# Gates stage: in which order one eviction walks over keys and tokens

### What is the reference?

```python
top_s, top_j = lax.top_k(cand_s, PEER_TOPK)
idx = jnp.take_along_axis(cand_i, top_j, axis=-1)     # i1 * 128 + i2
gate = jax.nn.softmax(top_s, axis=-1)
...
u = u_experts[it]
act = jax.nn.gelu(jnp.einsum('td,thkd->thk', xt, u), approximate=False) * gt
return jnp.einsum('thk,thkd->td', act, v_experts[it])
```

### Which lines change?

The eviction is one ScalarE copy of 512 elements per partition. Both its access patterns are turned. Before, the walk had the token outside and the key inside: PSUM was read in order, and in `stage` the keys of one token lie 64 floats (256 bytes) apart. After it, the walk has the key outside and the four tokens inside: in `stage` four neighbouring floats are written and then the walk goes 256 bytes on, and in PSUM the four tokens of a key lie 128 floats (512 bytes) apart. The same values go to the same places.

```diff
                 act.wait_ge(S["hot_used"], n + G + 1)
-                act.activation(stage[e][:, :, bass.ds(at, G)].rearrange("p i n -> p n i"), PS[:, g, :].rearrange("p (n i) -> p n i", n=G),
+                act.activation(stage[e][:, :, bass.ds(at, G)], PS[:, g, :].rearrange("p (n i) -> p i n", n=G),
                                ACT.Copy).then_inc(S["table_ready"], 1)
```

### What does the profiler show before the change?

One profiled execution on the slowest core, in us unless ns is written; L12 is line 12 of the kernel. 1 busy time (PEld: TensorE's weight loads), 2 busy tenths in 40 slices (PEclk: granted clock), 3 DMA queues, 4 the chain that ended last, 5 costly groups with the idle time before them and its releaser, 6 DMA issues.

```text
span 2445.4 us, 34976 instructions
## 1 busy us (share of the span) xinstructions
PE 2142.5 (88%) x12419; PEld 1876.3 (77%) x12419; DVE 1635.9 (67%) x3217; ACT 840.4 (34%) x1532; POOL 878.3 (36%) x708
## 2 busy tenths in 40 slices
PE   8897898878898898056669999999999999999997
PEld 7795587656674898045559999899999998898896
DVE  0523244423324599988658888888888888888888
ACT  2313233322223111079923333333333333333333
POOL 0001010000000000010057777667777766676672
PEclk9998899989999899589979999999999999999998
DMA  6311222134341000023499999999999999999994
GB/s 225 114 44 51 69 87 77 45 126 135 107 181 46 26 1 2 0 103 137 172 343 357 367 370 356 361 368 355 371 367 358 366 367 348 370 365 352 364 361 180
DMA packets 193494, 537.67 MB, mean 220 GB/s; under 512 B 19797, under 2 KB 76410, under 8 KB 191610
## 3 DMA queue, kind: packets, MB, share of 16 engines
q1 hardware_dynamic: 119376, 267.53, 30.7%
q0 software_dynamic: 73728, 268.47, 28.6%
q10 hardware_dynamic: 298, 0.55, 0.1%
HBM read 505.35 MB, written 31.15 MB: 219 GB/s over the span
## 4 chain that ended last, share of the span: by engine, by line
PE 45%; DMA 5%; issue 3%; DVE 2%; ACT 1%; SPq 0%; ACTq 0%; DVEq 0%; POOLq 0%; POOL 0%
PE PS L2106 19%; PE PS L2118 19%; PE PS L2095 4%; DMA u<-in_u_experts 3%; PE PS L1878 3%; ACT first L1898 1%; DMA vraw<-in_v_experts 1%; DMA gates<-stage 1%; DVE vacc L2169 0%; DVE v_l L2196 0%; DVE rows L2155 0%; DVE first L1861 0%; DVE yo L2182 0%; DVE yo L2186 0%; ACT uT_h L2041 0%
## 5 line engine op out<-in xcount | busy, mean ns | idle before, releaser
L2021 POOL DMA_INDIRECT rows<-in_u_experts,eidx x256 | 425.7, 1663 | 247.8 <-POOLq L160 167.0
L2106 PE MATMUL PS<-h_hi,uT_h 128*128 128x384 f32 x1024 | 355.2, 347 | 0.0
L2106 PE MATMUL PS<-h_hi,uT_l 128*128 128x384 f32 x1024 | 344.7, 337 | 0.0
L2106 PE MATMUL PS<-h_lo,uT_h 128*128 128x384 f32 x1024 | 343.6, 336 | 0.0
L2169 DVE SCALAR_TENSOR_TENSOR vacc<-rows,egate,vacc 128x1024 f32<-128x1024 f32 x254 | 329.6, 1298 | 2.2
L2155 DVE SCALAR_TENSOR_TENSOR rows<-rows,htok 128x1024 f32<-128x1024 f32 x256 | 310.0, 1215 | 6.6 <-DMA rows<-in_u_experts,eidx 6.5
L2145 DVE TENSOR_TENSOR uT_l<-PS,uT_h 128x512 fp32r<-128x512 f32 x256 | 177.2, 692 | 201.0 <-ACT uT_h L2041 201.0
L2118 PE MATMUL PS<-v_h,a_h 128*128 128x512 f32 x768 | 310.8, 405 | 0.0
L2118 PE MATMUL PS<-v_l,a_h 128*128 128x512 f32 x768 | 300.0, 391 | 0.0
L2021 POOL DMA_INDIRECT rows<-in_v_experts,eidx x256 | 271.7, 1061 | 59.0 <-issue 43.6
L2041 ACT ACTIVATE uT_h<-PS 128x512 fp32r<-128x512 f32 x256 | 153.5, 599 | 365.6 <-PE PS L2095 365.6
(11 more groups left out here) (342 smaller groups left out, 3717.9 us busy)
## 6 DMA issues: line engine op xcount, KB each, us to landing
u<-in_u_experts SPq DMA_DIRECT2D x128, 512.0 KB, 8.2
vraw<-in_v_experts SPq DMA_DIRECT2D x128, 512.0 KB, 5.8
gates<-stage SPq DMA_DIRECT2D x6, 4096.0 KB, 11.4
gt<-gates SPq DMA_DIRECT2D x32, 768.0 KB, 9.3
wada_b<-in_w_ada SPq DMA_DIRECT2D x16, 1024.0 KB, 5.1
wada<-in_w_ada SPq DMA_DIRECT2D x8, 1024.0 KB, 11.9
kc<-in_cache_sb_k SPq DMA_DIRECT2D x8, 1024.0 KB, 7.6
vc<-in_cache_sb_v SPq DMA_DIRECT2D x8, 1024.0 KB, 5.4
```

Source lines behind the costliest of these rows:

```text
L2021: pool.indirect_dma_start(out=rows[n % R][:], out_offset=None, in_=A["u_experts" if kind == "u" else "v_experts"][0], in_offset=bass.Indir ...
L2106: mm = pe.matmul(PS[:, 1, 0:DN], uT[q % 2][w][:, k, :], h[m][:, k, :], start=k == 0 and (w, m) == PASSES[0], stop=k == KD - 1 and (w, m) = ...
```

### What were the times without the change?

| | us |
|---|---|
| median of 3 runs | 2451.96 (2449.65 to 2453.88) |
| the profiled execution | 2447.22 |
| its span in the profile | 2445.4 |
| gates phase, first mark to last eviction | 1043.58 to 1217.28 |
| busy in 1150 to 1200: PE / DVE / ACT / POOL | 33.02 / 41.63 / 50.00 / 0.00 |
| granted TensorE clock in 1150 to 1200 | 1.00 |
| eviction, L1905, x96: min / median / max | 1.025 / 1.277 / 1.305 |
| weighing, L1898, x288: min / median / max | 0.363 / 0.597 / 0.660 |

### What happened to the run time?

New time over old: 0.989, so faster.

| | before | after |
|---|---|---|
| median, runs taken side by side | 2450.81 us (2447.07 to 2453.88, 4 runs) | 2424.78 us (2423.00 to 2432.45, 4 runs) |
| ratio, 95% interval | | 0.989 (0.987 to 0.991) |
| the profiled execution / its span | 2447.22 / 2445.4 us | 2425.51 / 2423.8 us |
| first to last eviction, by their starts | 1055.53 to 1216.26, 160.73 us | 1054.97 to 1191.36, 136.39 us |
| a group (that stretch over 95) | 1.692 us | 1.436 us |

A forecast was written before the change was run, and what follows sets the result against it. The prediction took ScalarE to pace the gates stage, then the round from weighing over TensorE to eviction: 1.69 - 1.45 = 0.24 us x 95 = 23 us saved, giving 2429 us, range 2418 to 2455.

The forecast's parts named there:

- ScalarE sets the pace of the stage, and the stage lies on the path to the end: Gates stage: ScalarE busy all 50.00 us of 1150 to 1200, 1.69 us a group; nearly all of a saving reaches the end.
- The scattered writes cost 0.42 us an eviction, the scattered reads nothing: Eviction in the gates stage: 1.02 us against a plain 0.60; writes 256 bytes apart cost the difference, reads 512 apart nothing.
- a slower kernel: Evictions: scattered PSUM reads cost three slots an element against two for scattered writes; 40 us more, 2492 us; chance of slower 0.20.
- no change: Evictions: scattered reads cost just two slots, as the scattered writes do; kernel within 0.2%, chance 0.18.
- a penalty at each step to a new 16 bytes: Eviction's SBUF writes: each access crossing to a new 16-byte line pays; four floats fill one line.
- The eviction then holds ScalarE for 0.43 us: Gates stage after the change: each eviction holds ScalarE for about 0.43 us instead of 0.85.
- VectorE's 1.33: Gates stage: VectorE's own pace, 1.33 us a group when nothing holds it, would allow a saving of 34 us.
- The eviction can start 2.47 us after its weighing, over the product on TensorE: Gates stage: a group passes from weighing over TensorE to eviction; weighing starts at 1196.89, eviction can start 2.47 us later.
- So two groups take 2.90 us, 1.45 each: Gates stage: the way from weighing to eviction, plus the eviction's 0.43 us, makes two periods, 1.45 us each.
- The sum: a saving of 23 us, 2429 us: Whole kernel: 1.69 - 1.45 = 0.24 us a group, times 95, saves 23 us; 2429 us, chance of faster 0.62.

### Why was the prediction right, and where its sizes were off?

The main cause: in the kernel before, the gates stage was held by ScalarE, and each of its 96 evictions was slow because it wrote every float 256 bytes from the last. With four neighbouring floats written together the eviction takes 0.60 us instead of 1.02 us (the last one of the stage, with nothing queued ahead), and holds ScalarE for 0.48 to 0.55 us instead of 0.85 when others queue behind it; a group of four tokens takes 1.436 us instead of 1.692. A variant with the new reads and the old writes took 1.02 us for that eviction and 2451.28 us in all; one with the new writes and the old reads took 0.60 us and 2427.13 us. So the writes are the cause, shown from both sides, and ScalarE's reads of PSUM in jumps of 512 bytes added nothing to either.

Point by point:

- *ScalarE sets the pace of the stage, and the stage lies on the path to the end.* Right. It was busy for all 50.00 us of 1150 to 1200 before. From the last eviction on, the chain of waits is still the last store, the experts' first loads, and then the experts; it moved forward as a whole, with the start of the last eviction going from 1216.26 to 1191.36, 24.9 us.
- *The scattered writes cost 0.42 us an eviction, the scattered reads nothing.* Right, and only now shown; the prediction said that it had no row for such a read, and left 0.20 for a slower kernel, if reads were dearer than writes, and 0.18 for no change. Its reason, a penalty at each step to a new 16 bytes, came out in part only. With two floats written together, and so twice the steps, the last eviction still took 0.60 us, and one in the queue was 0.02 to 0.03 us longer: it is being alone that costs a float 0.82 ns.
- *The eviction then holds ScalarE for 0.43 us.* Mis-sized. The prediction took the whole 0.42 us off the hold of 0.85; measured are 0.48 us when the eviction stands queued and up to 0.55 in a stretch where ScalarE had waited for it (1151.78 to 1152.33). The three weighings of a group, counted at 0.84 us, held ScalarE for 0.87 to 0.89. So ScalarE's own pace is 1.35 to 1.36 us a group, just over VectorE's 1.33, which the prediction took for the limit.
- *The eviction can start 2.47 us after its weighing, over the product on TensorE.* Mis-sized the other way. The rows it was read from give 2.40 us from the start of the weighings to the end of the product; no row shows the rest as it stands. The 2.40 us held a group of weighings of 1.17 us, in the slow kernel. In the changed kernel the group takes 0.97 to 0.99 us, and the eviction starts 2.35 us after its weighing (1152.33 to 1154.68), of which 0.13 us lie between the product's end and the eviction. Why the weighings were shown 0.2 us longer in the slow kernel, though they held ScalarE for no more than 0.85 us, stays open.
- *So two groups take 2.90 us, 1.45 each, because a group must pass from its weighing over TensorE to its eviction.* The mechanism is right; that the number is so near is partly luck, because the two errors work against each other: 2.35 + 0.49 = 2.84 us for one such round (1152.33 to 1155.17), and 2.90 for the one between (1150.80 to 1153.70), whose eviction waits its turn on ScalarE. The mean over the stage is 1.436 us a group. That this round is what binds, and not VectorE, which was busy 48.27 of 50 us and stands in the chain of waits, was shown from two sides: with one more group weighed ahead the period fell to 1.36 us with VectorE's work unchanged; with VectorE's work cut to 39.49 of 50 us the period stayed at 1.437 us.
- *The sum: a saving of 23 us, 2429 us.* The stage gave 24.3 us over 95 periods, and the kernel 26.0 us by the medians, with an interval on the ratio that spans 22 to 32 us. Within the stage nothing was given back that the periods had gained. In the two profiled executions the time from the last eviction's end to the end of the span was 1228.1 us before and 1231.8 after, so that their spans differ by 21.6 us only. In the four variants that write at least two floats together it was 1229.5 to 1231.5 us, and in the one with the old writes 1225.3. Whether a faster stage lengthens what follows by some us, or this is scatter between single executions, was not tested. Scatter of that size is there: the stage's first eviction came anywhere from 1055.0 to 1061.6 us, though nothing ahead of the stage was altered.

### What carries over to other kernels?

Compare an eviction with a plain one of the same size in the same trace: where it is longer, look at the side that writes to SBUF, and give each stop of the walk at least two neighbouring floats, even if the reads from PSUM then jump; this was measured for steps of 256 bytes between stops and of 512 bytes between reads. Before counting the whole saving, follow one item round the loop over all engines that it passes; here the round, 2.84 us for two groups, left 0.08 us a group of the saving unused until the weighings were issued one group further ahead. And when a profile names an engine as the one waited for, check it against the start times, or take work off that engine: VectorE looked full at 48.27 of 50 us, and with a fifth of that gone the pace was the same.

### What did the runs show of the hardware that was not expected?

- A ScalarE copy of 512 floats per partition from PSUM takes 0.60 us whether it reads them in order or 512 bytes apart. The Trainium skill ("PSUM — Partial Sum Buffer", Specifications) says of matmuls that access patterns which are not contiguous slow them markedly; for ScalarE's reads the runs show no slowing: 0.60 us either way.
- Two neighbouring floats at a stop, 256 bytes apart, are written almost as fast as four: 0.60 us for the last eviction of the stage, 0.02 to 0.03 us more for those in the queue, against 1.02 us for one float at a stop. Three at a stop were not run.
- The duration shown for a ScalarE instruction can be much longer than the time it holds the engine, and can grow while that time stays. The same eviction reads 0.60 us in the changed kernel and up to 0.91 us with the weighing two groups ahead, while a queued one holds the engine for 0.48 us in both; three weighings read 0.97 and up to 1.30 us, and hold it for 0.87 to 0.89. Whether the rest is a wait in the queue was not tested; the starts are what to read.
